# The last stage of a one-core MoE decoder step: the two-expert sum as products with diagonal matrices

**Profiler page.** One profiled execution on the slowest core, in us unless ns is written; L12 is line 12 of the kernel. 1 busy time (PEld: TensorE's weight loads), 2 busy tenths in 40 slices (PEclk: granted clock), 3 DMA queues, 4 the chain that ended last, 5 costly groups with the idle time before them and its releaser, 6 DMA issues.

```text
span 1768.1 us, 21657 instructions
## 1 busy us (share of the span) xinstructions
PE 1591.5 (90%) x8140; PEld 1282.7 (73%) x8140; DVE 734.4 (42%) x873; ACT 394.6 (22%) x482; POOL 340.8 (19%) x213
## 2 busy tenths in 40 slices
PE   4799999999999999989999998995799999999920
PEld 2459999999999999779999986875444444444400
DVE  3531035775443888563232334655011111111147
ACT  3462111212111111213222122331111111111133
POOL 2202212222221322112222221000111111001044
PEclk9699999999999999999999999995899999999955
DMA  9551112231112222113232335223899999999753
GB/s 406 220 197 69 48 54 60 59 90 49 47 47 60 70 79 78 30 30 89 59 89 60 89 93 175 108 85 132 342 361 365 366 374 366 369 370 365 282 215 120
DMA packets 54086, 290.40 MB, mean 164 GB/s; under 512 B 6792, under 2 KB 6792, under 8 KB 38928
## 3 DMA queue, kind: packets, MB, share of 16 engines
q1 hardware_dynamic: 40592, 241.06, 38.6%
q0 software_dynamic: 7984, 28.91, 4.2%
q10 hardware_dynamic: 5472, 19.93, 2.8%
HBM read 239.80 MB, written 50.79 MB: 164 GB/s over the span
## 4 chain that ended last, share of the span: by engine, by line
PE 80%; DVE 6%; issue 6%; POOL 3%; ACT 3%; DMA 3%; POOLq 0%; ACTq 0%; DVEq 0%; SPq 0%
PE ps L630 44%; PE ps L808 15%; PE ps L819 8%; PE ps L719 5%; POOL w_lo L1119 2%; PE ps L793 2%; DVE we L1605 1%; PE ps L751 1%; DMA raw<-w_out 1%; ACT S L929 1%; ACT w_hi L874 1%; PE ps L741 1%; PE ps L683 1%; PE ps L615 1%; DMA G<-xT 1%
## 5 line engine op out<-in xcount | busy, mean ns | idle before, releaser
L1119 POOL TENSOR_TENSOR w_lo<-raw,w_hi 128x1024 fp32r<-128x1024 f32 x92 | 223.3, 2428 | 750.0 <-ACT w_hi L874 687.0
L630 PE MATMUL ps<-h_hi,w_hi 128*128 128x344 f32 x1440 | 308.0, 322 | 15.5 <-POOL w_lo L1119 9.7
L630 PE MATMUL ps<-h_lo,w_hi 128*128 128x344 f32 x1440 | 306.3, 321 | 0.0
L630 PE MATMUL ps<-h_hi,w_lo 128*128 128x344 f32 x1440 | 304.7, 320 | 0.0
L808 PE MATMUL ps<-we,xgT 128*128 128x512 f32 x608 | 269.2, 596 | 0.0
L630 PEld LDWEIGHTS ps<-h_hi,w_hi 128*128 128x128 f32 x1440 | 241.3, 188 | 22.3 <-issue 22.2
L630 PEld LDWEIGHTS ps<-h_lo,w_hi 128*128 128x128 f32 x1440 | 244.0, 189 | 0.0
L630 PEld LDWEIGHTS ps<-h_hi,w_lo 128*128 128x128 f32 x1440 | 240.7, 188 | 0.0
L808 PEld LDWEIGHTS ps<-we,xgT 128*128 128x128 f32 x608 | 113.4, 192 | 128.4 <-issue 128.4
L1293 DVE SCALAR_TENSOR_TENSOR G<-G,sm 128x1024 f32<-128x1024 f32 x120 | 183.9, 1532 | 20.8 <-DVE G L1293 18.8
L874 ACT ACTIVATE w_hi<-raw 128x1024 fp32r<-128x1024 f32 x92 | 97.0, 1055 | 212.2 <-PE ps L630 208.2
(11 more groups left out here) (241 smaller groups left out, 1672.8 us busy)
## 6 DMA issues: line engine op xcount, KB each, us to landing
we<-w_exp SPq DMA_DIRECT2D x38, 2048.0 KB, 12.9
we<-w_exp SPq DMA_DIRECT2D x38, 1024.0 KB, 7.4
raw<-w_gate SPq DMA_DIRECT2D x32, 768.0 KB, 5.2
y_scratch<-yb ACTq DMA_DIRECT2D x38, 512.0 KB, 12.5
y_scratch<-zeros SPq DMA_DIRECT2D x64, 256.0 KB, 5.3
raw<-w_mix SPq DMA_DIRECT2D x14, 1024.0 KB, 4.9
h_f_area<-w_mod SPq DMA_DIRECT2D x8, 1024.0 KB, 21.9
m<-w_mod SPq DMA_DIRECT2D x8, 1024.0 KB, 6.8
```

Of the source, the lines that this page charges most:

```text
L630: mmi = pe.matmul(ps[:, 3 * s + a, 0:TT], w[:, s, k, :], rr[:, k, a, :], start=(k == 0 and x == 0), stop=(k == nk - 1 and x == 2))
L1119: pool.tensor_tensor(w_lo[:, s, :, :].rearrange("p k n -> p (k n)"), raw[:, s, :], w_hi[:, s, :, :].rearrange("p k n -> p (k n)").bitcast( ...
```

**Old kernel.**

| what | value |
|---|---|
| time, median of 3 runs | 1766.01 us (1765.88 to 1769.23) |
| span of the profiled execution | 1768.1 us |
| PE / DVE / ACT / POOL busy over the span | 90% / 42% / 22% / 19% |
| last expert product ends | 1692.3 us |
| first gather issued | 1697.3 us |
| busy in 1719 to 1768 us (49 us): DVE / ACT / POOL | 36.91 / 20.88 / 22.94 us |
| DMA share in 1704 to 1712 / 1719 to 1768 us | 0.98 / 0.36 |
| granted TensorE clock in 1692 to 1704 / after 1704 us | 0.63 / 0.50 |

**Reference program.**

```python
def _hier_moe(h, pr, li):
    ...
    weights = p_g[:, None] * top_p / jnp.sum(top_p, axis=-1, keepdims=True)   # two per token
    ...
    y = jax.ops.segment_sum(ys * slot_w[:, None], slot_tok, num_segments=t + 1)[:t]
    return y.astype(h.dtype)

def _rmsnorm(x, g):
    y = x * lax.rsqrt(jnp.mean(x * x, axis=-1, keepdims=True) + EPS)
    return y * g
...
    x = x + g2 * _hier_moe(h2.reshape(n * l, D_MODEL), pr, li).reshape(n, l, D_MODEL)
y = _rmsnorm(x, pr['final_g'])
```

**Patch.** DVE builds 18 diagonal matrices (one for each choice and tile, holding that tile's routing weights) from the identity, in the memory of `xgT` and `hmT`. PE multiplies each gathered tile by its diagonal matrix and accumulates the two choices in PSUM, four tiles of PSUM in rotation. DVE reads the sum from PSUM in the product with `g2r`. The last norm is one DVE operation (row factor times `final_g`), two tiles behind. ACT keeps the square and the root; POOL only issues gathers. `x1` tiles 6 to 8 get room of their own in `we` and are loaded when `y_out` allows it.

```diff
@@ -365,10 +365,10 @@
         fg_in, g2_in = sem("fg_in"), sem("g2_in")
         y12_in = [sem("y12_in%d" % j) for j in range(TILES)]
         x1_in = [sem("x1_in%d" % j) for j in range(YB)]
-        y1_scaled = sem("y1_scaled")
+        y_mixed = sem("y_mixed")
         c_sq_in, c_sq = sem("c_sq_in"), sem("c_sq")
         c_var, c_rstd = sem("c_var"), sem("c_rstd")
-        c_normed, c_done = sem("c_normed"), sem("c_done")
+        diag_done, c_done = sem("diag_done"), sem("c_done")
         out_st = [sem("out_st%d" % j) for j in range(YB)]
 
         y12 = we[:, :, :].rearrange("p a n -> p (a n)").rearrange("p (t c n) -> p t c n", c=2, n=D)
@@ -385,14 +385,22 @@
             a, b = R3[name]
             return r3[:, a:b]
 
+        def x1_tile(t):
+            n = tile_rows(t)[1]
+            return x1[0:n, t, :] if t < YB else we[0:n, WB - 1, (t - YB) * D:(t - YB + 1) * D]
+
+        def diag(choice, t):
+            j = choice * TILES + t
+            return xgT[:, j // KD, j % KD, :] if j < 2 * KD else hmT[:, j - 2 * KD, :]
+
         def send(sp, t):
             at, n = tile_rows(t)
             sp.wait_ge(c_done, t + 1)
-            sp.dma_start(O["y"][at:at + n, :], x1[0:n, t % YB, :]).then_inc(out_st[t % YB], 16)
+            sp.dma_start(O["y"][at:at + n, :], x1_tile(t)).then_inc(out_st[t % YB], 16)
 
         def load_x1(sp, t):
             at, n = tile_rows(t)
-            sp.dma_start(x1[0:n, t % YB, :], x1d[at:at + n, :]).then_inc(x1_in[t % YB], 16)
+            sp.dma_start(x1_tile(t), x1d[at:at + n, :]).then_inc(x1_in[t % YB], 16)
 
         def load_rows(sp, dst, dst_s, vec, done):
 
@@ -555,11 +563,13 @@
             sp.dma_start(fg[:, :], A["final_g"]).then_inc(fg_in, 16)
             for t in range(YB):
                 load_x1(sp, t)
+            sp.wait_ge(y_out[0], 16 * rest + 16)
+            sp.wait_ge(y_out[1], 16 * rest + 16)
+            for t in range(YB, TILES):
+                sp.wait_ge(x1_in[t % YB], 16)
+                load_x1(sp, t)
             for t in range(TILES):
                 send(sp, t)
-                if t >= 1 and t + YB - 1 < TILES:
-                    sp.wait_ge(out_st[t - 1], 16)
-                    load_x1(sp, t + YB - 1)
             for j in range(YB):
                 sp.wait_ge(out_st[j], 16 * (2 if j + YB < TILES else 1))
             sp.wait_ge(stored, 16 * 7)
@@ -845,6 +855,21 @@
             with pe.If(odd < 1):
                 down(2 * rest + 1, 3, 8 * rest + 8)
 
+            def mix(t):
+                n = tile_rows(t)[1]
+                pe.wait_ge(y12_in[t], 32)
+                if t >= 4:
+                    pe.wait_ge(c_sq_in, t - 3)
+                for a in range(2):
+                    for ch in range(2):
+                        mmi = pe.matmul(ps[0:n, 2 * (t % 4) + a, :], diag(ch, t)[0:n, 0:n],
+                                        y12[0:n, t, ch, a * 512:(a + 1) * 512], start=(ch == 0), stop=(ch == 1))
+                mmi.then_inc(y_mixed, 1)
+
+            pe.wait_ge(diag_done, 1)
+            for t in range(TILES):
+                mix(t)
+
 
         @block.scalar
         def _(act):
@@ -1068,28 +1093,15 @@
             act.wait_ge(y_out[0], 16 * rest + 16)
             act.wait_ge(y_out[1], 16 * rest + 16)
 
-            def scale_y1(t):
-                n = tile_rows(t)[1]
-                act.wait_ge(y12_in[t], 32)
-                act.activation(y12[0:n, t, 0, :], y12[0:n, t, 0, :], ACT.Copy, scale=wts[0:n, 0, t:t + 1]
-                               ).then_inc(y1_scaled, 1)
-
-            scale_y1(0)
             for t in range(TILES + 1):
-                if t + 1 < TILES:
-                    scale_y1(t + 1)
                 if t < TILES:
-                    n, j = tile_rows(t)[1], t % YB
+                    n, at = tile_rows(t)[1], 2 * (t % 4)
                     act.wait_ge(c_sq_in, t + 1)
-                    act.activation(y12[0:n, t, 0, :], x1[0:n, j, :], ACT.Square, accum_out=cs[0:n, 2 * (t % 2):2 * (t % 2) + 1]
-                                   ).then_inc(c_sq, 1)
+                    act.activation(y12[0:n, t, 0, :], x1_tile(t), ACT.Square, accum_out=cs[0:n, at:at + 1]).then_inc(c_sq, 1)
                 if t:
-                    n, v = tile_rows(t - 1)[1], 2 * ((t - 1) % 2) + 1
+                    n, v = tile_rows(t - 1)[1], 2 * ((t - 1) % 4) + 1
                     act.wait_ge(c_var, t)
                     act.activation(cs[0:n, v:v + 1], cs[0:n, v:v + 1], ACT.Sqrt).then_inc(c_rstd, 1)
-                    act.wait_ge(c_rstd, t)
-                    x = x1[0:n, (t - 1) % YB, :]
-                    act.activation(x, x, ACT.Copy, scale=cs[0:n, v:v + 1]).then_inc(c_normed, 1)
 
 
         @block.gpsimd
@@ -1171,11 +1183,6 @@
                         y12[0:n, t, ch, :], None, yd,
                         bass.IndirectOffsetOnAxis(ap=slots[0:n, j:j + 1].bitcast(U32), axis=0)
                     ).then_inc(y12_in[t], 16)
-            pool.wait_ge(fg_in, 16)
-            for t in range(TILES):
-                n, x = tile_rows(t)[1], x1[0:tile_rows(t)[1], t % YB, :]
-                pool.wait_ge(c_normed, t + 1)
-                pool.tensor_tensor(x, x, fg[0:n, :], ALU.mult).then_inc(c_done, 1)
 
 
         @block.vector
@@ -1595,31 +1602,42 @@
             hidden_columns(2 * rest + 1)
             copy_y(2 * rest + 1, rest, 1)
 
+            for ch in range(2):
+                for t in range(TILES):
+                    n = tile_rows(t)[1]
+                    last = ts(diag(ch, t)[0:n, 0:n], ident[0:n, 0:n], wts[0:n, ch, t:t + 1], None, MUL)
+            last.then_inc(diag_done, 1)
             dve.wait_ge(g2_in, 32)
+            dve.wait_ge(fg_in, 16)
 
             def combine(t):
-                n, j = tile_rows(t)[1], t % YB
-                a, b_, x = y12[0:n, t, 0, :], y12[0:n, t, 1, :], x1[0:n, j, :]
-                dve.wait_ge(y1_scaled, t + 1)
-                dve.wait_ge(y12_in[t], 32)
-                link(stt(b_, b_, wts[0:n, 1, t:t + 1], a, MUL, ADD))
-                link(tt(b_, b_, g2r[0:n, 0 if t < TILES - 1 else 1, :], MUL))
-                dve.wait_ge(x1_in[j], 16 * (t // YB + 1))
-                tt(x, x, b_, ADD).then_inc(c_sq_in, 1)
+                n = tile_rows(t)[1]
+                y, x = y12[0:n, t, 1, :], x1_tile(t)
+                dve.wait_ge(y_mixed, t + 1)
+                link(tt(two(y), ps[0:n, 2 * (t % 4):2 * (t % 4) + 2, :], two(g2r[0:n, 0 if t < TILES - 1 else 1, :]), MUL))
+                dve.wait_ge(x1_in[t % YB], 16 * (t // YB + 1))
+                tt(x, x, y, ADD).then_inc(c_sq_in, 1)
 
             def last_norm(t):
-                n = tile_rows(t)[1]
-                total, rstd = (cs[0:n, 2 * (t % 2) + a:2 * (t % 2) + a + 1] for a in range(2))
-                dve.wait_ge(c_sq_in, t + 1)
+                n, at = tile_rows(t)[1], 2 * (t % 4)
+                total, rstd = (cs[0:n, at + a:at + a + 1] for a in range(2))
                 dve.wait_ge(c_sq, t + 1)
                 link(ts(rstd, total, 1.0 / D, EPS, MUL, ADD))
                 dve.reciprocal(rstd, rstd).then_inc(c_var, 1)
 
-            for t in range(TILES + 1):
+            def finish(t):
+                n, at = tile_rows(t)[1], 2 * (t % 4)
+                x = x1_tile(t)
+                dve.wait_ge(c_rstd, t + 1)
+                stt(x, x, cs[0:n, at + 1:at + 2], fg[0:n, :], MUL, MUL).then_inc(c_done, 1)
+
+            for t in range(TILES + 2):
                 if t < TILES:
                     combine(t)
-                if t:
+                if 1 <= t <= TILES:
                     last_norm(t - 1)
+                if t >= 2:
+                    finish(t - 2)
 
 
 # ---- launch: host code lays the arrays out, and builds constants that depend on shapes alone ----
```

**Effect.** New time over old: 0.9897, so faster.

The changed kernel takes 1747.72 us (median of 4 runs, 1744.66 to 1751.33) against 1765.95 us before (median of 4 runs, 1763.68 to 1769.23). The ratio is 0.9897, with a 95% interval of 0.9880 to 0.9914. It is faster by 18.2 us; the forecast was 14 us and 1752 us, with a range from 1748 to 1758.

A forecast was written before the change was run, and what follows sets the result against it. DVE was taken to pace the last stage: 1703.1 + 1.5 + 6.0 = 1710.6 for the first mix, DVE turns to 1746.2, norms 3, store 5.0, end 1754; span 14 us shorter, so 1752 us, range 1748 to 1758.

The forecast's parts named there:

- 38.6 us for DVE's nine tiles: Last stage, after the first mix at 1710.6: third DVE turn done at 1722, six more to 1746.2, remaining norms 3 us.
- A tile costs DVE 3.97 us with POOL quiet: Last stage: an undisturbed DVE tile took 3.97 us before; with five operations kept, some 4.05 us after the change.
- the first three: DVE's first three last-stage turns: DVE follows PE for two tiles and finishes its third turn at 1722.
- the closing norms: End of DVE's last-stage work: norms remaining after the nine turns end at 1746.2, put at 3 us.
- The store 5.0 us.: End of the last stage: the store after DVE's remaining norms takes 5.0 us, bringing the end to 1754.
- PE starts at half clock; 2.5 us added to the first mix.: Start of last stage: PE, idle since 1692, starts at half clock; 2.5 us added, full clock expected behind it.
- The residual loads ahead of the gathers, 1.5 us.: Before the first gathered tile: three residual loads move ahead of the gathers and delay it by 1.5 us.
- The way it could have ended slower: Last stage: PE stays at 1.2 GHz, nine mixes at 6.74 us, time 1773 us; chance of slower 0.05.

**Why the prediction was nearly right, and too small.**

The main cause of the gain is what the prediction named. Before, POOL's multiplies by `final_g` held the DVE operations that read two SBUF operands. With those multiplies left out and nothing else changed, the time DVE spends on the nine tiles fell from 53.2 to 37.7 us, and the whole kernel from 1766.4 to 1749.3 us. The change as a whole gave 1747.72 us, against a forecast of 1752 and a range that began at 1748.

The failed steps are two terms of the forecast's sum: 5.0 us for the last store, which measured 2.5, and 38.6 us for DVE's nine tiles, which took 36.3. The last stage is counted here from DVE's last copy of an expert block (at 1692.4 us before) to the end, in three parts: the start, up to DVE's first operation on a tile, then DVE's part, then the tail. The forecast's sum gives 61.8 us for it, and it took 57.8 us, against 75.7 before.

- **"A tile costs DVE 3.97 us with POOL quiet", and so 4.05 us after the change.** The first number is right: without the multiplies the turns are 3.98 us. The second was too long. The forecast added 0.08 us for the new operations, but in the changed kernel DVE's five operations take 3.84 us: the next operation starts 1.18 us after the start of the last norm (1716.26 to 1717.44), but started 1.31 us after that of the weighted sum (1708.07 to 1709.38). DVE's part was forecast at 38.6 us and took 36.3, 2.3 us less. Of that, 1.2 us come from six turns at 3.84; 0.8 us from the first three, which were put at 11.4 us and took 10.6 (with 3.45, 3.45 and 4.05 the forecast's own numbers give 10.95); and the rest from the closing norms.
- **"The store 5.0 us."** This step failed: a wait was taken for a store. The 5.0 us between POOL's last multiply and the end were carried over to the changed kernel as the time of a store. The store and its wait took 2.1 us of them (1763.1 to 1765.2); in the other 2.9 the program waited for the drain of POOL's queue, which ran to 1767.8, and in the changed kernel that wait is gone. There the end is 2.5 us behind the last DVE operation: another 2.5 us too much. With the norm put back on ACT and POOL in the changed kernel (1751.9 us) the late drain returned, again 4.7 us behind POOL's last multiply.
- **"PE starts at half clock; 2.5 us added to the first mix."** Right in kind, a little small. The first mix (the product with the diagonal matrices for the first tile) took 6.67 us for a forecast of 6.0, and 3.81 us when PE was kept busy ahead of it, so the clock costs 2.9 us. The forecast read this from the first expert product, with 1.8 us at half clock before it; the rows it names do not show those 1.8 us, but the trace does (products from 1249.12 to 1250.88, granted clock 0.50). The Trainium skill, "TensorE: Matmul & The Clock Gate", section "Part 1: The HAM clock gate", says that the throttled clock is the default and that activity releases it; the granted clock of 0.50 through most of the first mix, then 1.00, agrees.
- **"The residual loads ahead of the gathers, 1.5 us."** Borne out as far as traces can: from DVE's last copy to the first gathered tile it is 10.7, 11.5 and 11.6 us in the three profiled kernels that load residual tiles 6 to 8 late, and 12.4, 12.6 and 13.1 in the three that load them ahead of the gathers, 1.4 us more on average. It was not changed by itself.
- **The way it could have ended slower** (PE at 1.2 GHz throughout, 1773 us) did not occur: the clock rose before the first mix ended at 1706.83 and was 1.00 until 1732, with only the mix of the last, 8-row tile running on behind that, and PE's 3.43 us a tile (1710.16 to 1713.59) stayed below DVE's 3.84.

The three errors make up the difference of 4.0 us: the start 0.9 us longer than forecast (19.07 against 18.2), DVE's part 2.3 shorter, the tail 2.5 shorter. So the start's error hid a part of the other two. The forecast's time was 4.3 us above the measured one.

The two halves of the change are not additive. The final norm on DVE alone, with POOL only gathering, gave 1751.0 us (15.4 faster). The sum on PE alone, with the norm on ACT and POOL, gave 1751.9 us (14.5 faster). Both gave 1747.7 (18.2 faster). Both work on the same holds, which cost 15.4 us before: the first takes them all away by removing the multiplies. The second leaves 5.8 us of them, as the product then reads PSUM and is not held, and it gives DVE fewer operations. Beside the norm on DVE, the products on PE shorten DVE's part from 46.5 to 36.3 us, pay 6.3 us at the start and so are worth 3.9 us of the stage. What the own room for residual tiles 6 to 8 is worth was not tried by itself. Neither before nor with the norm on DVE alone, where these tiles are loaded late, did DVE wait for them, so their early loads may be a cost (some 1.4 us at the start) without a gain; that is not shown.

**What to carry to other kernels.**

When DVE operations of one shape have two durations, look at what POOL does at that moment before counting DVE's work: one more operation on DVE can be cheaper than the same work on POOL beside it. If POOL must stay, DVE operations beside it that read one operand from PSUM may escape the hold, as they did here. And split a tail into its store and each queue's closing drain before carrying it over to a kernel in which another engine ends last.

**What the runs showed of the hardware that was not expected.**

- POOL's drain ended 4.7 us after the recorded end of its last multiply in both kernels that end on POOL (1763.10 to 1767.8, and 1743.04 to 1747.8), and 4.7 to 6.7 us after POOL's last gather in the other four. In the changed kernel DVE's ended with its last operation, at 1743.1.
- In the kernel before, a scalar-tensor-tensor operation recorded from 1720.80, 0.57 us before POOL's first multiply, was still held through three of them (8.62 us in place of 1.28) and ended 1.10 us after the third. The Trainium skill, in "SBUF — State Buffer", section "SBUF: two separate sides", says that whichever starts first gets the ports; by the recorded starts this row does not agree, though spans on POOL are rough. In the changed kernel with the norm back on ACT and POOL, a residual sum recorded from 1715.66, while the first of two POOL multiplies in a row ran (1714.23 to 1718.90 for both), ended at 1719.99, 1.09 us after the second: it did not get in between them.
- A product of a PSUM and an SBUF operand took 1.20 us in the middle of a POOL multiply, where a sum of two SBUF operands took 1.90 to 4.33 us.
- Kept busy, PE held 2.4 GHz through 2.9 us of idleness ahead of the first mix; after 12.5 us of idleness it started at 1.2 GHz. Behind a wait of 3.60 us the last expert product took 3.69 us in three of the six profiled executions, and 5.15, 6.74 and 6.76 us in the others.
